# A hybrid encoder step on 8 cores: scores as pairs of 64-row matmuls, the near keys' bias after the exponential, and a new order of layer 0

## The diff under test

The scores of the two maps become two matmuls of 64 rows each for a key block, at row positions 0 and 64 of the array, into two banks, one for each map; the zeros in the query tile are gone and its copy is one instruction. The identity matmuls go. Instead the bias table is exponentiated once at the start, and VectorE multiplies the exponentials of the two nearest key blocks by it (NM); PV takes that piece last. The step that adds the last bias of the gated MLP's norm writes ZVB on GpSimd, without VectorE's copy. G1b and G3 of VectorE become G1c and G3b and stand later; A0c, CACHE, W1 and VONES stand earlier in a tile, and the load X moves from the end of one tile to the start of the next.

```diff
@@ -142,7 +142,7 @@
     out.extend([("SETM", 0, 0), ("K", 0, 0), ("K", 1, 0), ("SETN", 0, 0), ("V", 0, 0), ("V", 1, 0), ("SETR", 0, 0), ("SETW", 0, 0), ("Q", 0, 0), ("Q", 1, 0), ("SETC", 0, 0)])
-    out.extend((k, 0, 0) for k in ("G2", "G2b", "G1", "G2c", "G0", "G1b", "G2d", "G3", "ZV"))
+    out.extend((k, 0, 0) for k in ("G2", "G2b", "G1", "G2c", "G0", "G1b", "G1c", "G2d", "G3", "G3b", "ZV"))
     out.append(("QK", 0, (0, 0)))
@@ -152,6 +152,8 @@
             beside.append(("V", n + 1, 0))
+        if n > 0 and n + 2 < NT:
+            beside.append(("X", n + 2, 0))
         if n > 0:
@@ -166,16 +168,22 @@
             beside.append(("A0", n + 2, 0))
+        if n == 0:
+            beside.append(("VONES", 0, 0))
+        if n < SAMPLE - 1:
+            beside.extend(("CACHE", n, k) for k in range(3) if 3 * n + k < 8)
+        if SAMPLE + 3 <= n < SAMPLE + 9:
+            beside.append(("W1", n - SAMPLE - 3, 0))
         if n > 0:
...
             beside.append(("G0", n + 1, 0))
+        if n + 2 < NT:
+            beside.append(("A0c", n + 2, 0))
         beside.append(("G4", n, 0))
...
             beside.append(("O", n - 1, 0))
-        if n + 2 < NT:
-            beside.append(("A0c", n + 2, 0))
         if n + 1 < NT:
@@ -185,23 +193,15 @@
         if n + 1 < NT:
-            beside.append(("G2d", n + 1, 0))
+            beside.extend([("G1c", n + 1, 0), ("G3b", n + 1, 0), ("G2d", n + 1, 0)])
         if n > 0:
...
             beside.append(("ZV", n + 1, 0))
-        if n + 3 < NT:
-            beside.append(("X", n + 3, 0))
-        if n == 0:
-            beside.append(("VONES", 0, 0))
-        if n < SAMPLE - 1:
-            beside.extend(("CACHE", n, k) for k in range(3) if 3 * n + k < 8)
         if n == SAMPLE + 1:
...
             beside.append(("STATE", 0, 0))
-        if SAMPLE + 3 <= n < SAMPLE + 9:
-            beside.append(("W1", n - SAMPLE - 3, 0))
         if n == NT - 1:
@@ -211,6 +211,8 @@
             for q in range(nq):
+                if q == 0:
+                    out.append(("NM", n, h))
                 out.extend(slots[h * nq + q])
@@ -374,7 +376,7 @@
         elif kind == "QK":
-            for c in range(len(halves(n, x[1]))):
+            for c in range(2):
                 use((*piece, c), S_BANKS[turn["S"] % 3])
@@ -396,13 +398,6 @@
-def halves(n, q):
-
-    j0, j1 = chunks(n)[q]
-    cut = max(j0, j1 - 256 // width_of(n))
-    return [(cut, j1)] + ([(j0, cut)] if cut > j0 else [])
-
-
 def chunks(n):
@@ -505,7 +500,7 @@
     wmT = sb0("wmT", [128, 4, 128], BF16)
-    qT = sb0("qT", [128, 2, 4, 2, 128], BF16)
+    qT = sb0("qT", [128, 2, 4, 128], BF16)
     xs = sb0("xs", [128, 1024], BF16)
@@ -590,8 +585,7 @@
     idb_ready, ones_ready, half_ready, eps_ready, va_ones, vs_ones = (sem(n) for n in ("idb_ready", "ones_ready", "half_ready", "eps_ready", "va_ones", "vs_ones"))
-    q_zero = sem("q_zero")
-    bias_prep, bias_ready = sem("bias_prep"), sem("bias_ready")
+    bias_prep, bias_ready, bias_exp, near_ready = (sem(n) for n in ("bias_prep", "bias_ready", "bias_exp", "near_ready"))
     scales, lam_prod, lam_exp, lam_ready = (sem(n) for n in ("scales", "lam_prod", "lam_exp", "lam_ready"))
@@ -752,31 +746,24 @@
                 w = width_of(n)
-                last = blocks_of(n) - 1
                 keys = KS if n == SAMPLE else KT
-                bias = BTS if n == SAMPLE else BT
                 at.wait_ge(k_bf, n + 1)
                 at.wait_ge(*copied("Q", n, 0))
-                at.wait_ge(bias_ready, 2)
                 if n == SAMPLE:
-                    at.wait_ge(*copied("SETN", 0, 0, 0))
-                    at.wait_ge(*copied("SETN", 0, 0, 1))
                     for j in range(2):
                         at.wait_ge(ck_in[j], 32)
-                at.wait_ge(q_zero, 1)
-                for k, (j0, j1) in enumerate(halves(n, q)):
-
-                    b = uses[(*piece, k)][0]
-                    sc = bank[b][:, 0 : (j1 - j0) * 2 * w].rearrange("p (j c t) -> p j c t", c=2, t=w)
-                    at.wait_ge(*free(*piece, k))
-                    near_j = max(j0, last - 1) if q == 0 and k == 0 else j1
-                    if near_j < j1:
-
-                        pe.matmul(sc[:, near_j - j0 : j1 - j0, :, :], idb[:, :], bias[:, h, 2 - (j1 - near_j) : 2, 0:w].unsqueeze(2).to_broadcast([128, j1 - near_j, 2, w]), start=True, stop=False)
-                    for j in [*range(near_j, j1), *range(j0, near_j)]:
-                        s = key_slot(n, j)
-                        mm = pe.matmul(sc[:, j - j0, :, :], keys[:, h, s * 128 : (s + 1) * 128], qT[:, n % 2, h, :, 0:w], start=j < near_j, stop=j < near_j or j == last)
-                    mm.then_inc(full[b], 1)
+                j0, j1 = chunks(n)[q]
+                sc = []
+                for c in range(2):
+                    at.wait_ge(*free(*piece, c))
+                    sc.append(bank[uses[(*piece, c)][0]])
+                for j in range(j0, j1):
+                    s = key_slot(n, j)
+                    for c in range(2):
+                        r = slice(64 * c, 64 * c + 64)
+                        mm = pe.matmul(sc[c][:, (j - j0) * w : (j - j0 + 1) * w], keys[r, h, s * 128 : (s + 1) * 128], qT[r, n % 2, h, 0:w], start=True, stop=True, tile_position=(64 * c, 0))
+                        if j == j1 - 1:
+                            mm.then_inc(full[uses[(*piece, c)][0]], 1)
             elif kind == "PV":
@@ -788,15 +775,17 @@
                 at.wait_ge(*free(*piece))
-                nb = blocks_of(n)
+                nq = len(chunks(n))
                 for c in range(2):
-                    for q in range(len(chunks(n))):
+                    for q in [*range(1, nq), 0]:
                         p = place[n, x, q] % NPT
-                        for k, (j0, j1) in enumerate(halves(n, q)):
-                            at.wait_ge(*copied("QK", n, (x, q), k))
-                            for j in range(j0, j1):
-                                o = (2 * (j - j0) + c) * w
-                                mm = pe.matmul(bank[b][0:w, c * 130 : (c + 1) * 130], PT[:, p, k, o : o + w], values[:, key_slot(n, j), x, :], start=q == 0 and k == 0 and j == j0, stop=j0 == 0 and j == j1 - 1)
+                        j0, j1 = chunks(n)[q]
+                        at.wait_ge(*copied("QK", n, (x, q), c))
+                        if q == 0:
+                            at.wait_ge(near_ready, 4 * n + x + 1)
+                        for j in range(j0, j1):
+                            o = (j - j0) * w
+                            mm = pe.matmul(bank[b][0:w, c * 130 : (c + 1) * 130], PT[:, p, c, o : o + w], values[:, key_slot(n, j), x, :], start=q == 1 % nq and j == j0, stop=q == 0 and j == j1 - 1)
                     mm.then_inc(pv_done, 1)
@@ -881,12 +870,7 @@
                 at.wait_ge(pv_done, 8 * (n - 1) if n >= 2 else 0)
-
-                at.wait_ge(q_zero, 1)
-                for c in range(2):
-                    r = slice(c * 64, (c + 1) * 64)
-                    op = act.activation(out=qT[r, n % 2, :, c, :], in_=bank[b][r, :].rearrange("p (h t) -> p h t", h=4), func=AF.Copy)
-                op.then_inc(out[b], 1)
+                act.activation(out=qT[:, n % 2, :, :], in_=bank[b][:, :].rearrange("p (h t) -> p h t", h=4), func=AF.Copy).then_inc(out[b], 1)
             elif kind == "SETR":
@@ -896,6 +880,13 @@
                 act.activation(out=lamt[:, :, :], in_=bank["pS0"][:, 128:384].rearrange("p (k d) -> p k d", k=4), func=AF.Copy).then_inc(out["pS0"], 1)
+            elif kind == "SETN":
+
+                at.wait_ge(bias_ready, 2)
+                act.activation(out=BT[:, :, :, :], in_=BT[:, :, :, :], func=AF.Exp, scale=0.125).then_inc(bias_exp, 1)
+                for k in range(2):
+                    at.wait_ge(*copied("SETN", 0, 0, k))
+                act.activation(out=BTS[:, :, :, :], in_=BTS[:, :, :, :], func=AF.Exp, scale=0.125).then_inc(bias_exp, 1)
             elif kind == "SETC":
@@ -936,9 +927,10 @@
                     at.wait_ge(pv_done, 8 * m + 2 * g + 2)
-                for k, (j0, j1) in enumerate(halves(n, q)):
+                j0, j1 = chunks(n)[q]
+                e = (j1 - j0) * w
+                for k in range(2):
                     b = uses[(*piece, k)][0]
-                    e = (j1 - j0) * 2 * w
                     at.wait_ge(*complete(*piece, k))
@@ -1052,6 +1044,18 @@
                 dve.tensor_copy(BTS[:, :, 0, :], turned[1][:, :, 0:NSAMPLE]).then_inc(out[uses[(*piece, 1)][0]], 1)
+            elif kind == "NM":
+
+                w = width_of(n)
+                table = BTS if n == SAMPLE else BT
+                p = place[n, x, 0] % NPT
+                at.wait_ge(bias_exp, 2)
+                for k in range(2):
+                    at.wait_ge(*copied("QK", n, (x, 0), k))
+                j0, j1 = chunks(n)[0]
+                near_j = max(j0, j1 - 2)
+                pt = PT[:, p, :, (near_j - j0) * w : (j1 - j0) * w].rearrange("p c (j t) -> p c j t", t=w)
```

(22 more changed lines are left out.)

## What the kernel has to compute

```python
def _diff_attn(q, k, v, q_pos, k_pos, rel_bias, lam):
    """q (B,Tq,H,2,d), k (B,Tk,H,2,d), v (B,Tk,H,Dv); returns (B,Tq,H,Dv)."""
    s = jnp.einsum('bqhcd,bkhcd->bhcqk', q, k).astype(jnp.float32) * (A_HALF_DIM ** -0.5)
    bias = rel_bias[_t5_bucket(k_pos[None, :] - q_pos[:, None])]
    s = s + jnp.transpose(bias, (2, 0, 1)).astype(jnp.float32)[None, :, None]
    allowed = (k_pos[None, :] // CHUNK) <= (q_pos[:, None] // CHUNK)
    s = jnp.where(allowed[None, None, None], s, -jnp.inf)
    p = jax.nn.softmax(s, axis=-1)
    w = p[:, :, 0] - lam * p[:, :, 1]
    return jnp.einsum('bhqk,bkhe->bqhe', w.astype(v.dtype), v)
...
    out_a = o.reshape(bsz, t, A_WIDTH) * jax.nn.silu(g_a)
    zu = jax.nn.gelu(u_b).reshape(bsz, t, B_GROUPS, B_GROUP_DIM)
    zv = _layernorm(jax.nn.gelu(v_b).reshape(bsz, t, B_GROUPS, B_GROUP_DIM), gv_ln_g, gv_ln_b)
    out_b = (zu * _spatial_gate(zv, w_s, b_s)).reshape(bsz, t, B_WIDTH) * jax.nn.silu(g_b)
    y = x + jnp.einsum('bte,ed->btd', jnp.concatenate([out_a, out_b], axis=-1), w_out)
```

## Baseline

| | |
|---|---|
| time, median of 3 runs | 1726.39 us (1723.74 to 1727.31) |
| the profiled execution's own time | 1726.84 us |
| its span on the slowest core | 1725.3 us |
| TensorE busy | 1520.5 us (88%) |
| VectorE busy | 901.1 us (52%) |
| ScalarE busy | 904.2 us (52%) |
| GpSimd busy | 583.7 us (34%) |
| score pieces' last matmul starts | 1008.7 us |

### Its profile

The page is one execution under the profiler, slowest core; times in us unless marked ns, Lnnn a source line. Parts: engine busy times, 40 slices in busy tenths (PEclk is TensorE's granted clock), DMA queues, the critical chain, the costliest instruction groups (busy, mean ns, idle before and its releaser), DMA issues.

```text
span 1725.3 us, 39697 instructions; the slowest of 8 cores (1711.1 to 1725.3 us)
## 1 busy us (share of the span) xinstructions
PE 1520.5 (88%) x13518; PEld 897.2 (52%) x13518; DVE 901.1 (52%) x1800; ACT 904.2 (52%) x1856; POOL 583.7 (34%) x812
## 2 busy tenths in 40 slices
PE   4577998989999888999999767999998999999984
PEld 3244755666767455666777454444444444444432
DVE  2256565545545666656564430326365553636466
ACT  2234556566776455676777532435445353545353
POOL 2455454544444555555444440100101110010012
PEclk9799999999999999999999878899999999999997
DMA  9746213242311221121111234744544555454433
GB/s 194 116 73 90 76 58 82 68 99 57 93 38 44 68 75 59 53 75 51 62 55 46 63 89 88 170 132 129 159 139 137 164 155 151 132 169 120 137 101 146
DMA packets 113895, 173.08 MB, mean 100 GB/s; under 512 B 33985, under 2 KB 74961, under 8 KB 113698
## 3 DMA queue, kind: packets, MB, share of 16 engines
q1 hardware_dynamic: 90962, 131.21, 25.4%
q0 software_dynamic: 22736, 39.33, 11.9%
HBM read 132.57 MB, written 60.00 MB: 112 GB/s over the span
## 4 chain that ended last, share of the span: by engine, by line
PE 51%; DVE 14%; DMA 12%; issue 9%; ACT 6%; POOL 4%; SPq 3%; DVEq 1%; another core or an unknown queue 0%; ACTq 0%; POOLq 0%
PE pS L837 5%; PE pA L825 5%; PE pB L825 5%; DMA vo<-T 5%; PE pB L690 4%; PE pO L799 4%; PE pA L690 4%; PE pS L825 4%; PE pM L860 3%; PE pT L860 3%; DMA w<-w_in 3%; PE pS L778 2%; SPq L1462 2%; PE pA L707 2%; PE pB L811 2%
## 5 line engine op out<-in xcount | busy, mean ns | idle before, releaser
L943 ACT ACTIVATE PT<-pS 128x512 bf16<-128x512 f32 (+2 forms) x390 | 213.9, 573 | 87.9 <-PE pS L778 87.3
L690 PE MATMUL pB<-w,xnT 128*128 128x512 bf16 x640 | 156.0, 388 | 10.8 <-DMA w<-w_in 10.5
L799 PE MATMUL pO<-VA,PT 128*128 128x130 bf16 x2176 | 146.2, 222 | 18.1 <-DVE T L1138 15.8
L690 PE MATMUL pA<-w,xnT 128*128 128x512 bf16 x640 | 153.5, 383 | 6.7 <-DMA w<-w_in 6.1
L837 PE MATMUL pS<-U,cw 128*32 128x512 bf16 (+3 forms) x2560 | 128.5, 344 | 23.2 <-DMA U<-u_scr 15.8
L799 PEld LDWEIGHTS pO<-VA,PT 128*128 128x128 bf16 x2176 | 134.2, 99 | 25.4 <-issue 22.7
L778 PE MATMUL pS<-qT,KT 128*128 128x256 bf16 x726 | 132.2, 275 | 11.9 <-ACT PT L943 11.9
L943 ACT ACTIVATE PT<-pM 128x512 bf16<-128x512 f32 (+1 forms) x194 | 111.4, 574 | 57.0 <-PE pM L778 56.7
L1179 DVE SCALAR_TENSOR_TENSOR u<-tb,pB 128x512 bf16<-128x512 f32 (+2 forms) x72 | 45.3, 629 | 131.1 <-PE pB L825 106.4
L825 PE MATMUL pA<-XN,w1a 128*128 128x512 bf16 (+2 forms) x432 | 97.4, 371 | 10.1 <-ACT tb L969 7.1
L837 PEld LDWEIGHTS pS<-U,cw 128*32 128x32 bf16 x2560 | 57.5, 99 | 82.5 <-issue 41.7
(11 more groups left out here) (202 smaller groups left out, 3196.2 us busy)
## 6 DMA issues: line engine op xcount, KB each, us to landing
U<-u_scr SPq DMA_DIRECT2D x224, 135.0 KB, 3.0
x_scr<-xg SPq DMA_DIRECT2D x33, 512.0 KB, 2.6
x1n<-x_scr SPq DMA_DIRECT2D x33, 512.0 KB, 4.6
xg<-x SPq DMA_DIRECT2D x32, 512.0 KB, 4.2
xt<-x_scr POOLq DMA_DIRECT2D x32, 512.0 KB, 6.1
y<-xt SPq DMA_DIRECT2D x32, 512.0 KB, 2.9
ko<-T SPq DMA_DIRECT2D x32, 256.0 KB, 4.4
vo<-T SPq DMA_DIRECT2D x32, 256.0 KB, 4.5
```

The costliest lines, as they stand in the source:

```text
L690: mm = pe.matmul(bank[b][:, :], input_of(piece[1])[:, dt, :], w0[:, j, dt, :], start=dt == 0, stop=dt == 7)
L799: mm = pe.matmul(bank[b][0:w, c * 130 : (c + 1) * 130], PT[:, p, k, o : o + w], values[:, key_slot(n, j), x, :], start=q == 0 and k == 0 a ...
L943: act.activation(out=PT[:, p % NPT, k, 0:e], in_=bank[b][:, 0:e], func=AF.Exp, scale=0.125).then_inc(out[b], 1)
```

## Forecast, written ahead of the run

Layer 0 was taken to be bound by TensorE. From 1726 us, matmuls give 8 (26 + 60 - 78) and recovered idle time about 8, so 1710 us, range 1685 to 1738.

## On the chip

The edit saved 1.0% of the run time.

The changed kernel takes 1706.33 us (1704.4 to 1710.34), the kernel before beside it 1725.07 us: a ratio of 0.9899 (0.9867 to 0.9932), 17 to 19 us less. It is gained in layer 0: the 31st of its 33 tiles issues its last store 14 to 28 us earlier, depending on the core, in the profiled executions. The page after, slowest core; the row that begins with PE is the busy time of each engine.

What follows compares the result with a forecast made beforehand.

Steps and rivals of the forecast that it cites:

- bias -26 us: Layer 0 scores: removing the identity matmuls that add the bias, 120 of 512 columns at about 0.21 us, saves TensorE 26 us.
- pairs -60 + 78 = +18 us: Layer 0 scores: 1088 matmuls halved by pairing save 60 us; 648 tiling changes at 0.12 us cost 78 us.
- order -8 us: Layer 0: the new order recovers one or two of TensorE's 12.7 us idle per 200, about 8 us over the layer.
- VectorE's waits for tanh and the place of A0c: Layer 0: the order's claimed means, moving VectorE's tanh waits later and A0c forward, for about 8 us.
- should hide: Layer 0: time added to VectorE, 132 multiplications at 0.43 us, about 57 us, stays below TensorE's load unless a wait forms.
- The other side: Layer 0: tiling changes cost nearer 0.17 us and PV matmuls wait for multiplications, giving about 1742 us; chance of slower 0.20.

## Review

### Why the time was right and the reasons for it mostly were not

**The time.** 1710 us was forecast, 1706.3 measured, inside the range. The sum that led there had three terms, bias -26 us, pairs -60 + 78 = +18 us, order -8 us. Measured by kernels that leave parts out, the terms are: the new order alone -41.5 us (1684.1 against 1725.7), the multiplied bias on top of it +4 us (1688.2 us), the pairs on top of both +18 us (1706.3). Two terms missed, by 34 and 30 us, in opposite directions; that the total fitted is luck.

**The main cause** of the measured gain is the new order, and in it the place of the cache and weight loads. Moving them alone, from the end of a tile to its middle, gave a ratio of 0.9897 (16 to 18 us); with the load of x moved as well, 0.9877 (22 us). They had been issued beside the stores of K and V, which landed 8.3 and 9.6 us after their issue in the tiles with weight loads, 5.2 and 5.3 us once the cache and weight loads were moved, and 2.7 and 2.1 us with the load of x moved too. ScalarE's copy of the next gelu input waits for those stores. Its 26.2 us of such waits fell to 1.7 us and then to none; with all the loads moved, TensorE's waits for banks that ScalarE's exponentials empty fell from 17.8 to 4.3 us (core 4, 66 to 950 us). The other parts of the order gave 6 us (VectorE's scaling of the next input, A0c, earlier), 5 to 8 us (ZVB without VectorE's copy) and nothing clear (VectorE's gate steps G1c and G3b later).

**The order, where the forecast failed.** It took TensorE's 12.7 us of idle time in 400 to 600 us as what an order can recover, and expected one or two. That stretch is past most of the lost time. On core 4 the lead of the kernel with moved loads grows to 8 us before 180 us and from 9 to 27 us between 280 and 463 us; with the whole order it is 33 us at 463 us and 43 at the 31st tile's store. The step that failed is that the order acts through VectorE's waits for tanh and the place of A0c: the loads that it moved had no term, though the trace of the kernel before shows 26.2 us of ScalarE's waits for the V store.

**The bias, where the forecast failed.** The forecast took 26 us off TensorE and let VectorE's multiplications hide. The matmul side was right: TensorE's busy time between 66 and 900 us fell by 26.5 us when the identity matmuls went from the kernel with the new order. The step that failed is that VectorE's time "should hide". A multiplication was priced at 0.43 us, 132 of them at 57 us; it took 0.87 us on average in the changed kernel, 111 us for the 128 outside the running stream's tile. And VectorE, then busy for 70% of the time (584.4 of 834 us), was not free: TensorE waits for banks and tiles that VectorE hands on in order, and these waits grew by 27 us, from 34.0 to 60.7. In the old order the multiplied bias alone made the kernel slower, 1739.4 against 1725.7 us. There VectorE still has the ZVB copy, at which it waits 73.5 us for GpSimd in the kernel before (66 to 950 us); that this makes the difference to the new order is not shown.

**The pairs, where the total held and the reason only in part.** The forecast set 78 us of changes of tiling against 60 us of halved matmuls. The two 64-row matmuls of a pair start within 10 ns of each other, pairs follow at 0.055 us, and the changes of tiling cost 0.10 us each way, a little under the 0.11 and 0.13 us read at the convolution for the forecast. So a piece of four key blocks takes 0.42 us instead of 0.44, and one of one block loses 0.15 us. The kernel without pairs is 18 us faster, which was the forecast for this term, but the changes of tiling as measured don't give it: in each sequence and head 12 pieces are short (four each of one, two and three blocks), 96 in all, and 28 are full; at 0.20 us a piece all 324, with the running stream's 4, cost 65 us and save 60, a net 5 us. That the term fitted to the microsecond is luck too. The rest, some 13 us, isn't shown to have one cause. Two maps in two banks also changed other things: on core 4, over the 30 tiles between the 1st and the 31st store, TensorE waited 15.1 us for exponentials with the pairs and 5.3 without them, and 10.5 and 4.5 us for oT, while its waits for SGB fell from 33.6 to 25.4; the multiplication, which then waits for two exponentials instead of one, took 0.88 against 0.71 us, and ScalarE has 64 more exponentials. The Trainium skill, "TensorEngine Tiling (Array Packing)", Key Properties, says that changing the tiling mode drains TensorE; the gaps of 0.10 us on either side of the pairs agree with it.

**The other side.** The forecast's way to a slower kernel, changes of tiling at 0.17 us and PV waiting for the multiplication, did not come: the changes took 0.10 us, and PV waited for PT for only 4.5 us. But without the new order it would have been slower by 2% (ratio 1.0206).

### What to carry to other kernels

Look at what a reordering moves in the DMA queues before what it moves on the engines: here a 768 KB load issued a microsecond ahead of two 256 KB stores took their landing from 5.2 and 5.3 to 8.3 and 9.6 us, and the engine that reuses the buffer paid for it. Read idle time tile by tile from the whole layer, not from one quiet stretch; a table of when each tile's last store starts shows at once where a gain arises. Pairing half-height matmuls has to cover two changes of tiling, here 0.20 us against 0.055 us saved by a pair, so four pairs break about even; and matmul work handed to VectorE is won only if nobody waits in line behind it.

### What the runs showed of the hardware

A change between 128-row and 64-row tiles and back cost 0.10 us each way, between matmuls of 130 columns before and 512 columns behind, while the two row tiles ran side by side: a pair of 128 columns each had a pitch of 0.055 us, half that of one matmul of 256 columns (0.11 us).

VectorE's multiplication took from 0.28 us (some of those of 128x256) to 1.79 us on core 4 of the kernel after. A multiplication of 128x512 bf16 took 0.41 us where GpSimd's operation began only 0.04 us after it, 0.43 us where a one-column operation of GpSimd was in its last 0.10 us, and 1.08 us under GpSimd's wide operations. VectorE, then GpSimd:

```profile
601.19 1.08 DVE L1058 TENSOR_TENSOR PT<-PT,BT 128x512 bf16<-128x512 bf16 x1
...
608.92 0.41 DVE L1058 TENSOR_TENSOR PT<-PT,BT 128x512 bf16<-128x512 bf16 x1
609.26 1.48 DVE L1027 CAST KT<-T 128x512 bf16<-128x512 f32 x1
...
613.73 0.43 DVE L1058 TENSOR_TENSOR PT<-PT,BT 128x512 bf16<-128x512 bf16 x1 [1.59 <-ACT PT L935]
```

```profile
599.84 1.16 POOL L1313 TENSOR_TENSOR om<-T,SGB 128x512 bf16<-128x512 f32 x1 [2.10 <-DVE T L1120]
600.95 1.04 POOL L1287 TENSOR_TENSOR T<-T 128x512 f32<-128x512 f32 x1
...
608.96 1.49 POOL L1307 TENSOR_TENSOR ZVB<-T,gvbb 128x512 bf16<-128x512 f32 x1 [0.20 <-POOL T L1300]
```

The long one started at 601.19 us, 0.24 us into GpSimd's operation that ended at 601.99, and ended at 602.27, 0.28 us after that end. K's cast at 609.26 likewise ended 0.29 us after GpSimd's operation. The Trainium skill, "SBUF — State Buffer", Terms, says of the port pair that VectorE and GpSimd share that "the loser **fully blocks**, it doesn't share bandwidth"; the rows agree in kind, but 0.28 us is less than the 0.41 us of an undisturbed multiplication, so a part of it went on beside GpSimd. On average K's cast slid from 443 ns in the kernel before to 893 with the order alone and 1007 in the changed kernel, while V's went from 431 to 425. No kernel was run with GpSimd's work moved away, so this cause is read from the timelines and not tested by itself.
